# Streamed weights, x and ctx laid out by partition before the launch

**Profiler page.** How to read it: one execution, slowest core, us unless ns; L and a number is a source line. 1 busy time by engine, 2 the same in 40 slices (tenths; PEclk the granted TensorE clock), 3 DMA queues, 4 the chain that set the end, 5 groups by cost and what they waited for, 6 DMA issues and landing times.

```text
span 1695.8 us, 16411 instructions
## 1 busy us (share of the span) xinstructions
PE 1418.9 (84%) x6423; PEld 783.9 (46%) x6423; DVE 610.0 (36%) x913; ACT 262.2 (15%) x553; POOL 204.8 (12%) x286
## 2 busy tenths in 40 slices
PE   0899997889188777878787848999999899999998
PEld 0445455545154344444343424445444467875443
DVE  0300225623332223223232233126777456332731
ACT  2110004512000000000000012123233422211001
POOL 0000003330221111111111111000001022200000
PEclk9999999999589989899989878999999999999999
DMA  9764320002179999999999954211111100102101
GB/s 358 265 223 182 141 77 23 1 9 97 70 266 396 393 394 394 393 393 391 394 392 396 388 223 138 99 49 50 50 50 50 50 1 1 51 1 100 50 9 41
DMA packets 132837, 298.76 MB, mean 176 GB/s; under 512 B 10909, under 2 KB 11605, under 8 KB 132150
## 3 DMA queue, kind: packets, MB, share of 16 engines
q1 hardware_dynamic: 118368, 274.74, 43.4%
q0 software_dynamic: 6368, 12.81, 2.1%
q10 hardware_dynamic: 8054, 10.58, 1.8%
HBM read 294.35 MB, written 13.18 MB: 181 GB/s over the span
## 4 chain that ended last, share of the span: by engine, by line
PE 56%; DMA 22%; DVE 11%; issue 3%; ACT 3%; POOL 3%; SPq 1%; POOLq 0%; DVEq 0%; ACTq 0%
DMA ring<-in_w_up 19%; PE ps L1284 9%; PE ps L1211 8%; PE ps L1189 3%; PE ps L1549 3%; PE ps L1289 3%; PE ps L1099 3%; PE ps L1065 2%; PE ps L1384 2%; POOL arena L524 2%; DMA ring<-in_w_ada 2%; PE ps L1043 2%; DVE arena L1879 2%; PE ps L1521 1%; PE ps L1335 1%
## 5 line engine op out<-in xcount | busy, mean ns | idle before, releaser
L1211 PE MATMUL ps<-ring,arena 128*64 128x256 f32 x2048 | 270.8, 431 | 81.3 <-DMA ring<-in_w_up 80.5
L1211 PEld LDWEIGHTS ps<-ring,arena 128*64 128x64 f32 x2048 | 170.9, 156 | 193.8 <-issue 141.9
L1284 PE MATMUL ps<-arena,ring 128*128 128x512 f32 x512 | 224.3, 595 | 1.6 <-ACT arena L851 1.6
L1284 PEld LDWEIGHTS ps<-arena,ring 128*128 128x128 f32 x512 | 97.8, 191 | 124.8 <-issue 122.8
L1223 PE MATMUL ps<-ring,arena 128*64 128x512 f32 x512 | 116.9, 597 | 25.3 <-issue 25.3
L822 ACT ACTIVATE arena<-ps 128x256 f32<-128x256 f32 x32 | 12.3, 385 | 527.9 <-PE ps L1211 527.9
L1789 DVE TENSOR_SCALAR arena<-arena 128x256 f32<-128x256 f32 x32 | 9.4, 295 | 230.8 <-ACT arena L822 230.8
L583 POOL DMA_INDIRECT experts_results<-arena x34 | 34.3, 1008 | 421.5 <-DVE arena L1804 420.9
L1223 PEld LDWEIGHTS ps<-ring,arena 128*64 128x64 f32 x512 | 40.4, 136 | 81.2 <-issue 81.2
L1879 DVE RECIPROCAL arena<-arena 128x512 f32<-128x512 f32 x20 | 67.1, 3353 | 0.7
L1804 DVE TENSOR_TENSOR arena<-ps,arena 128x512 f32<-128x512 f32 x32 | 22.1, 692 | 122.9 <-PE ps L1223 122.9
(11 more groups left out here) (351 smaller groups left out, 1853.5 us busy)
## 6 DMA issues: line engine op xcount, KB each, us to landing
ring<-in_w_gate SPq DMA_DIRECT2D x32, 2048.0 KB, 20.0
ring<-in_w_up SPq DMA_DIRECT2D x32, 2048.0 KB, 22.9
ring<-in_w_down SPq DMA_DIRECT2D x32, 2048.0 KB, 20.5
ring<-in_w_in SPq DMA_DIRECT2D x16, 2048.0 KB, 8.3
ring<-in_w_ada SPq DMA_DIRECT2D x12, 2048.0 KB, 17.0
ring<-in_w_out SPq DMA_DIRECT2D x4, 2048.0 KB, 8.5
arena<-experts_results POOLq DMA_DIRECT2D x4, 1024.0 KB, 8.0
arena<-in_x ACTq DMA_DIRECT2D x2, 1024.0 KB, 15.5
```

The source lines that it names most:

```text
L1211: mm = pe.matmul(ps[64 * c:64 * c + 64, b, 0:256], xeT[:, u, k % 4, 64 * (k // 4):64 * (k // 4) + 64], w[:, k, 256 * c:256 * c + 256], sta ...
L1284: mm = pe.matmul(bank(b), w[:, k, c * P:(c + 1) * P], h3T[:, k, :], start=k == 0, stop=k == KD - 1)
```

**Timings so far.**

| what | value |
|---|---|
| median of 3 runs | 1698.82 us (1698.57 to 1703.46) |
| the profiled execution, its span | 1695.8 us |
| PE (TensorE matmuls) busy | 1418.9 us, 84% |
| DVE (VectorE), ACT (ScalarE), POOL (GpSimd) busy | 610.0, 262.2, 204.8 us |
| DMA packets | 132837, of which 10909 under 512 B and 687 of 8 KB or more |
| moved by DMA | 298.76 MB, mean 176 GB/s |
| chain that ended last | PE 56%, DMA 22%, DVE 11%, issue 3%, ACT 3%, POOL 3% |
| of it, waits for w_up / w_ada | 19% / 2% |
| from issue to landing of a block: w_gate, w_up, w_down, w_in, w_ada, w_out | 20.0, 22.9, 20.5, 8.3, 17.0, 8.5 us |

**Task.**

```python
def first_block(...):
    mod_l = (silu(c) @ w_ada[l] + b_ada[l]).reshape(b, N_MOD, 1, d)
    hl = modulate(rms_norm(xl, g_mix_norm[l]), sh1, sc1)
    pl = hl @ w_in[l]
    mix_l = concatenate([diff_attention(...), fourier_mix(fl, w_fourier[l])])
    xl = xl + gt1 * (mix_l @ w_out[l])
    xl = xl + gt2 * hier_moe(modulate(rms_norm(xl, g_ffn_norm[l]), sh2, sc2), ...)
    return rms_norm(xl, g_final)

# of hier_moe, for the tokens xb of an expert e:
    y = (silu(xb @ w_gate[e]) * (xb @ w_up[e])) @ w_down[e]      # 1024 -> 512 -> 1024

def hybrid_layer(...):
    proj = rms_norm_2(x, pre_w) @ w_in                           # 1024 -> 6152
    merged = sigmoid(merge_sb) * (o_sb @ w_branch_sb) + sigmoid(merge_gdn) * (o_g @ w_branch_gdn)
    return x + rms_norm_2(merged @ w_out, post_w)
```

**Change tried.**

`laid_out` is new and runs on the host. It copies every block of 2 MB so that the 16 KB of a partition lie together and the blocks one after another. The same rows and columns go to the same partitions and places of the ring as before, and x and ctx are turned to the order of their tiles in the same way. The eight columns `ab` of w_in_2 become an array of their own, padded with zeros, of 2 KB a partition: one transfer in place of a clearing by GpSimd and two transfers.

```diff
@@ -49,7 +49,7 @@
 SECOND = ["q", "k", "v", "gate_s", "gk", "gv", "gq", "gate_g", "ms0", "w_branch_sb_2", "ms1", "mg0", "w_branch_gdn_2", "mg1"]
 RING2 = 4
 
-CLEARED = {"cs": 1, "qscale": 3, "qz": 5, "fill": 6, "xg": 9, "stage": 10, "wab": 11, "qs": 13, "state": 16}
+CLEARED = {"cs": 1, "qscale": 3, "qz": 5, "fill": 6, "xg": 9, "stage": 10, "qs": 12, "state": 15}
 BROADCAST = {"lambda": 1, "gt1": 3, "ffn": 11, "rbias": 12, "postb": 13}
 
 def from_where(**counts):
@@ -106,7 +106,8 @@
 MERGE_AT = {point: n for n, point in enumerate(
     [("norm", n) for n in (1, 4, 6, 7)] + [("solve", pair, n) for pair in range(2) for n in range(4)] + [("state", 0)] + [("chunk", c) for c in range(8)])}
 COLS2 = {"q": 0, "k": 512, "v": 1024, "gate_s": 1536, "gq": 2048, "gk": 2560, "gv": 3072,
-         "gate_g": 3584, "ab": 4096, "ms0": 4104, "ms1": 4616, "mg0": 5128, "mg1": 5640}
+         "gate_g": 3584, "ms0": 4104, "ms1": 4616, "mg0": 5128, "mg1": 5640}
+AB_AT = 4096
 
 
 def constants():
@@ -157,6 +158,34 @@
 
 
 SQUARES = constants()["names"]
+
+
+def laid_out(inputs):
+
+    held = {name: np.asarray(value) for name, value in inputs.items()}
+
+    def blocks(w, starts, pk=False):
+        rows = w.reshape(P, KD, -1) if pk else w.reshape(-1, P, w.shape[1]).transpose(1, 0, 2)
+        return np.stack([rows[:, :, c:c + 512] for c in starts])
+
+    def by_partition(w):
+        return w.reshape(w.shape[:-2] + (w.shape[-2] // P, P, w.shape[-1])).swapaxes(-3, -2)
+
+    w2 = held["w_in_2"][0]
+    held["w_ada"] = blocks(held["w_ada"][0], range(0, 6 * D, 512), pk=True)
+    held["w_in"] = blocks(held["w_in"][0], range(0, 4 * 512, 512))
+    held["w_out"] = blocks(held["w_out"][0], (0, 512))
+    held["w_out_2"] = blocks(held["w_out_2"][0], (0, 512))
+    held["w_in_2"] = blocks(w2, [c for name, c in COLS2.items() if name != "ab"])
+    for name in ("w_branch_sb_2", "w_branch_gdn_2", "w_gate", "w_up", "w_down"):
+        held[name] = by_partition(held[name][0])
+    wab = np.zeros((P, KD, 64), np.float32)
+    for n in range(2):
+        wab[:, :, 32 * n:32 * n + H] = by_partition(w2[:, AB_AT + H * n:AB_AT + H * n + H])
+    held["w_ab"] = wab
+    for name, n in (("x", NT), ("ctx", NC)):
+        held[name] = held[name][0].reshape(n, P, D).transpose(1, 0, 2)
+    return held
 
 
 def program(nc, a, t, out, scratch):
@@ -387,36 +416,24 @@
         block_ = ctx.enter_context(nc.Block())
 
 
-        def cols(w, at_, n=512, pk=False):
-
-            way = "(p k) n -> p k n" if pk else "(k p) n -> p k n"
-            return w[:, at_:at_ + n].rearrange(way, p=P)
-
         def before_moe():
-            ada = a["w_ada"][0]
-            win = a["w_in"][0]
-            for r, columns in enumerate(((1536,), (1024,), (0, 512))):
+            for r, columns in enumerate(((3,), (2,), (0, 1))):
                 for j in range(4 * r, 4 * r + 4):
-                    yield cols(ada, 512 * j, pk=True)
-                for c0 in columns:
-                    yield cols(win, c0)
+                    yield a["w_ada"][j]
+                for j in columns:
+                    yield a["w_in"][j]
             for j in range(2):
-                yield cols(a["w_out"][0], 512 * j)
+                yield a["w_out"][j]
 
         def second_weights():
             for name in SECOND:
-                if name in COLS2:
-                    yield cols(a["w_in_2"][0], COLS2[name])
-                else:
-                    yield a[name][0].rearrange("(k p) n -> p k n", p=P)
+                yield a["w_in_2"][list(COLS2).index(name)] if name in COLS2 else a[name]
             for j in range(2):
-                yield cols(a["w_out_2"][0], 512 * j)
+                yield a["w_out_2"][j]
 
         def expert_weights(e):
             one = bass.ds(e, 1)
-            return (a["w_gate"][0, one].rearrange("a (k p) n -> p (a k) n", p=P),
-                    a["w_up"][0, one].rearrange("a (k p) n -> p (a k) n", p=P),
-                    a["w_down"][0, one].rearrange("a (k p) n -> p (a k) n", p=P))
+            return tuple(a[name][one].rearrange("a p k n -> p (a k) n") for name in ("w_gate", "w_up", "w_down"))
 
         def oz(q):
 
@@ -631,8 +648,6 @@
             for q in range(NT):
                 pool.dma_start(ygo[:, q, :, :].rearrange("p k n -> p (k n)"), y[q]).then_inc(sem(f"y_in_{q}"), 16)
 
-            pool.wait_ge(sem("x2"), NT)
-            nc.gpsimd.memset(wab, 0.0).then_inc(sem("cleared"), 1)
             pool.wait_ge(sem("x3"), NT)
             for m in range(2):
                 o = HD * (1 - m)
@@ -691,8 +706,8 @@
                 act.dma_start(lamv[0:1, n, :], a[name]).then_inc(sem("tables_in"), 16)
             act.dma_start(wf.rearrange("p (g d) -> p g d", g=H), a["w_fourier"][0].rearrange("g c d -> c g d")).then_inc(sem("tables_in"), 16)
             for n in range(2):
-                act.dma_start(xc[:, 2 * n:2 * n + 2, :], a["x"][0].rearrange("(q p) n -> p q n", p=P)[:, 2 * n:2 * n + 2, :]).then_inc(sem(f"x_in_{n}"), 16)
-            act.dma_start(xc[:, NT:NT + NC, :], a["ctx"][0].rearrange("(q p) n -> p q n", p=P)).then_inc(sem("ctx_in"), 16)
+                act.dma_start(xc[:, 2 * n:2 * n + 2, :], a["x"][:, 2 * n:2 * n + 2, :]).then_inc(sem(f"x_in_{n}"), 16)
+            act.dma_start(xc[:, NT:NT + NC, :], a["ctx"]).then_inc(sem("ctx_in"), 16)
 
             act.wait_ge(sem("c_in"), 32)
             nc.scalar.activation(ce, c2.rearrange("p m k -> p (m k)"), ACT.Exp, scale=-1.0).then_inc(sem("small_exp"), 1)
@@ -752,7 +767,7 @@
                     nc.scalar.copy(kT[:, n - H, 0:CTX], bank(4 + n % 2, CTX)).then_inc(sem("kc"), 1)
 
             act.wait_ge(sem("mixf_mm"), H)
-            act.dma_start(x1, a["x"][0].rearrange("(q p) n -> p q n", p=P)).then_inc(sem("x_again"), 16)
+            act.dma_start(x1, a["x"]).then_inc(sem("x_again"), 16)
 
             for h in range(H):
                 for q in range(NT):
@@ -834,10 +849,9 @@
                 act_link(act, nc.scalar.activation(logs[:, q:q + 1], sums[:, q:q + 1], ACT.Ln, scale=1.0 / D, bias=eps))
                 nc.scalar.activation(out_[:, q:q + 1], logs[:, q:q + 1], ACT.Exp, scale=-0.5).then_inc(sem("rms"), 1)
 
-            act.wait_ge(sem("cleared"), CLEARED["wab"])
-            for n in range(2):
-                c0 = COLS2["ab"] + H * n
-                act.dma_start(wab[:, :, 32 * n:32 * n + H], a["w_in_2"][0, :, c0:c0 + H].rearrange("(k p) n -> p k n", p=P)).then_inc(sem("wab_in"), 16)
+            act.wait_ge(sem("x2"), NT)
+            act.dma_start(wab, a["w_ab"]).then_inc(sem("wab_in"), 16)
+
             def second_wait(n, mm, first):
 
                 if n % 4 == 3:
@@ -1295,8 +1309,7 @@
             for n in range(12):
                 if n == 8:
 
-                    pe.wait_ge(sem("wab_in"), 32)
-                    pe.wait_ge(sem("cleared"), CLEARED["wab"])
+                    pe.wait_ge(sem("wab_in"), 16)
                     for k in range(KD):
                         mm = pe.matmul(ps[0:64, 0, :], wab[:, k, :], h3T[:, k, :], start=k == 0, stop=k == KD - 1)
                     mm.then_inc(sem("tensor_step"), 1)
@@ -2096,7 +2109,7 @@
     arrays, a, t = {}, {}, {}
     tables = constants()
     del tables["names"]
-    for held, views, prefix in ((inputs, a, "in_"), (tables, t, "table_")):
+    for held, views, prefix in ((laid_out(inputs), a, "in_"), (tables, t, "table_")):
         for name, value in held.items():
             value = np.ascontiguousarray(value)
             arrays[prefix + name] = value
```

**After the run.** New time over old: 0.9706, so faster.

| | before | after |
|---|---|---|
| median | 1699.57 us (1698.57 to 1703.46, 4 runs) | 1650.68 us (1648.39 to 1652.73, 4 runs) |
| ratio, 95% interval | | 0.9706 (0.9685 to 0.9727) |
| span of the profiled execution | 1695.8 us | 1647.0 us |
| DMA packets | 132837 | 31061 |
| first matmul on w_ada | 38.2 us | 25.3 us |

The medians differ by 48.9 us, the two profiled executions by 48.8. The chain of waits of the changed kernel (start us, us, what) gives the times in the table.

What follows compares the result with a forecast made beforehand. The prediction took weight transfers to bound the expert stage, with engines elsewhere mostly waiting on each other. From 1699 us it took 37 for the expert stage and 3 for the start, giving 1659 us, range 1636 to 1688.

Steps and rivals of the forecast that it cites:

- the main term: Expert stage: 16 KB pieces reach 428 GB/s, saving 2.5 us a pair, some 37 us over 15 pairs.
- the start: Opening, where TensorE waits for w_ada at 360 GB/s: larger pieces of w_ada and x save about 3 us.
- The transfers set the pace of the expert stage.: Expert stage: DMA share 1.04 at 394 GB/s; a pair takes 33.8 us against 24.6 us of TensorE.
- A piece costs each engine a fixed 9 ns and 75.5 ns per 2 KB.: Expert-weight loads: 84.5 ns for 2 KB and 160 ns for 4 KB per engine imply 613 ns for 16 KB.
- The long pieces might stream worse.: Expert stage: long pieces lose 5% rate or share unevenly; stage grows 25 us, total 1724 us; chance of slower 0.06.
- The rest keeps its time, and the clearing that was dropped lies on no path.: Rest of the kernel, DMA shares near 0.1: time unchanged; dropped clearing and 16-byte wab pieces on no chain row.

**Why the prediction came out as it did.**

The direction, the mechanism of the main term and the range (1636 to 1688 us) held; the total, 1659 us forecast against 1650.7 measured, was 8 us too high. Nearly all of that sits in one term, the start: 3 us were forecast, and TensorE was 10.2 us ahead when the expert stage began.

The main cause of the measured gain is the rate in the expert stage. There the kernel waits for 2 MB blocks of weights while the DMA engines are fully busy, and blocks of 128 pieces of 16 KB stream faster than blocks of 1024 pieces of 2 KB or 512 of 4 KB: 426 GB/s against 393. A piece is what lies together in HBM and goes to one partition. With the three expert weights laid out alone, and all else as before, the kernel took 1664.0 us against 1699.7, and its expert stage 482.7 us against 519.9.

Step by step:

- "The transfers set the pace of the expert stage." Right. The DMA share was 1.04 before and 1.01 after, and in both a pair of experts took much more than the 24.6 us that TensorE had needed with weights at hand: about 33.7 us before and 31.1 after.
- "A piece costs each engine a fixed 9 ns and 75.5 ns per 2 KB." Right as a fit. It was read from two levels of one-microsecond rates, 388 and 409 GB/s, of which the higher was taken for w_down with its 4 KB pieces. With all expert weights in 4 KB pieces the rate was 408 GB/s, with 16 KB pieces 426 (forecast 428). From these two alone: 4096 B at 25.5 GB/s per engine is 160.6 ns, 16384 B at 26.6 is 615.4 ns, hence 75.8 ns per 2 KB and 9.0 ns fixed. For 2 KB this gives 84.8 ns, hence 386 GB/s, and 388 was read. The fit carries a little of the gathers and scatters, which share the engines. Two other things changed with the size of the pieces. How far apart the pieces of a partition lie in HBM made no difference that shows: w_ada's 2 KB pieces, 24 KB apart, came at 386 GB/s when they had the engines to themselves, and those of w_gate and w_up, 256 KB apart, at 388. That long runs in HBM are read faster for a reason of their own was not separated, as a piece and a run are the same here. Where the 9 ns are spent, no run tells.
- "That is 37 us over the 15 pairs still to be loaded." Right: the stage lost 37.6 us.
- "The long pieces might stream worse." They did not; in ten slices of 41 us from about 495 us on the rate stayed between 425 and 427 GB/s.
- "At the start, where TensorE waits for w_ada, larger pieces save about 3 us." This is the step that failed: the first matmul on w_ada came 12.9 us earlier, and with everything but the expert weights laid out the kernel gained 13.3 us (9 to 21 by its interval). The term was sized by the rate alone; which bytes come first had no place in it. SyncE's queue brings w_ada, of which TensorE needs four blocks (8 MB) before its first matmul; ScalarE's queue brings tables, then x and ctx, which are needed later. Between 15 and 20 us the engines served as many packets from one queue as from the other: 351 and 352 before, 129 and 127 after. With 2 KB against 4 KB of x, w_ada had 0.71 MB of 2.04. With 16 KB against tables of at most 3 KB, it had 1.85 of 2.13. ScalarE's queue then got on more slowly, and most of x came behind w_ada (from issue to landing 23.0 us in place of 15.5). Two runs show both sides. The kernel before with x and ctx held back until the fourth block of w_ada was there, all pieces still 2 KB, started at 28.8 us and took 1689.4 us. The changed kernel with only w_ada back in 2 KB pieces started at 41.1 us and took 1665.0. The first of them also splits the 12.9 us: 9.5 are the order, for only 9.11 MB had to move before the first matmul in place of 13.44, and the other 3.4, from 28.76 to 25.35 us with 9.38 MB moved, are the rate. So the forecast was near in the part of the rate and left out the larger one.
- "The rest keeps its time, and the clearing that was dropped lies on no path." Right within a microsecond: from the expert stage's last group of matmuls to the end it took 703.3 us before and 702.3 after.

A rival for the expert stage was that SyncE's issue of 1024 pieces held the rate, as its instruction for w_up lasted 8.1 us before and 0.33 us after. This was a live rival: SyncE's instructions for blocks lasted 284 of 300 us before. With 4 KB pieces the one for w_up took 4.1 us and all of them 168 of 300 us, the DMA share was still 1.03, and the rate rose only to 408 GB/s, the level that the piece size forecasts. So issue did not hold the rate there. For 2 KB pieces it is argued only: the fit of the two longer sizes gives 386 GB/s for them, which leaves nothing for the issue to explain. The long instruction is most simply read as the queues behind it being full; no run shows this.

The Trainium skill, "DMA: Bandwidth & Descriptors", section Specifications, asks for 512 B or more for line rate. By that alone 2 KB pieces would already be at it and the expert stage would not have changed; the trace differs, 393 against 426 GB/s, and the measurement decides.

One thing stays open: how much of an earlier start is left later on. Of the 12.9 us, 11.7 were left at 222 us, 9.4 at the first block of w_out and 10.2 when the expert stage began. Between 300 and 355 us the granted clock of TensorE was 0.84 in the changed kernel and 1.00 before; that the loss in the attention stage comes from this is not shown. In the profiled execution with everything but the expert weights laid out, only 6.7 of 13.0 us were left when the expert stage began, with a granted clock of 0.91 from 226 to 300 us against 0.98 before. With x and ctx held back in the kernel before, the start gained 9.5 us and the first block of w_out came 9.5 us earlier, so an earlier start does not always lose. Why the clock was lower was not tried.

**What to carry to other kernels.**

Where a stage has a DMA share of 1, read the rate at two piece sizes from short slices, fit a fixed time per piece, and expect the gain by that fit; here 16 KB in place of a mix of 2 and 4 KB was worth 8% of the rate. Where two queues loaded at the same time, they shared the bytes in proportion to the sizes of their pieces: give the load that is needed first the longer pieces, or hold the other back. A gain of rate is worth its whole length only as long as the engines behind it have room, so work out their own pace first.

**What the runs showed of the hardware.**

- While both had work, the two queues took turns packet by packet whatever the sizes, from 15 to 20 us 351 to 352 before, 129 to 127 in the changed kernel, and 224 to 223 with w_ada alone back in 2 KB pieces. From 5 to 10 us in the changed kernel both queues had 144 packets, one with 2.10 MB and the other with less than 0.01: a piece of a few bytes took a turn as one of 16 KB did.
- A single packet of the loads lasted a median of 88 ns at 2 KB and 164 ns at 4 KB in the kernel before, 164 ns with all expert weights in 4 KB pieces, and 614 ns at 16 KB in the changed kernel; the 4-byte ones among them lasted 9 ns (600 to 900 us). That is the fixed time of the fit.
- The rate of one core's loads reached 426 GB/s with 16 KB pieces. The Trainium skill, "DMA: Bandwidth & Descriptors", section "Where 436 GB/s comes from", puts the ceiling of the ports at 435 GB/s, and that of HBM for one core at about 358; with one core running, the trace stayed under the first, as stated, and went past the second.
- SyncE's instruction for a block lasted 0.33 us for 128 pieces and, in the full expert stage, a median of 8.1 us for w_up in 1024 pieces, 5.3 for w_down in 512, and 4.1 for w_up in 512.
